# Dummy products on TensorE in two places of a hybrid decoder layer: 14 before the state part, 8 before the second output group

## The chip, the cores and the metric

The kernel runs on the 8 cores of one Trainium2 chip, in two dies of four (cores 0 to 3, 4 to 7). The metric is the device time in microseconds of the slowest core; lower is better. All cores run the same program. Core c computes the output rows of the c-th block of 128 tokens, and sees the keys and values of that block and of all before it (padded in front with zeros to 1024 tokens), so the amount of work does not depend on the core, and no core waits for another.

## The reference, cut to what matters

The layer takes x (1024 tokens by 1024 features) and 256 memory tokens, and adds to x the normed output of three head groups: an mLSTM (4 heads of 128), a stick-breaking attention (4 heads of 64) and a cross-attention into the memory (4 heads of 64).

```python
h = rmsnorm(x, g_pre)
u = h @ w_in                      # 1024 x 4104, split into q,k,v,o,z of the groups
qk = causal_dwconv(concat([q_m, k_m]), conv_w, conv_b)
q_m2, k_m2 = split(silu(qk), 2)
h_m = mlstm_chunkwise(q_m2, k_m2, v_m, i_m + i_bias, f_m + f_bias)
y_m = sigmoid(o_m) * head_rmsnorm(h_m, g_mlstm_head) * silu(z_m)
y_s = head_rmsnorm(stick_breaking_attention(q_s, k_s, v_s), g_sb_head) * silu(z_s)
kv = rmsnorm(mem, g_mem) @ w_mem_kv
y_c = head_rmsnorm(memory_cross_attention(q_c, k_c, v_c), g_mem_head) * silu(z_c)
y = concat([y_m, y_s, y_c]) @ w_out
x = x + rmsnorm(y, g_post)
```

## The kernel before, in words

Every large product is taken in three passes of the fp32r type: each operand is a high part plus a low remainder (`whi`/`wlo` for weights, `ht[:, 0]`/`ht[:, 1]` for the tokens), and high by high, high by low and low by high are summed in one PSUM bank, over 8 tiles of 128 features (24 products of a group). Weights come in panels of 256 columns (1 MB each): SyncE issues the DMA, ScalarE writes the high part (`high`), VectorE the low part (`low`, L1229), TensorE multiplies. Small products in plain float32 (state, scores, transposes) stand between them.

Each engine has one queue whose order is written out by hand; semaphores join them. No planner reorders anything. TensorE's order in the stretch that the change touches is:

- `half_tile(0, 0)` to `half_tile(3, 0)`: the keys of the four mLSTM heads, first 512 tokens (24 products of 128x512 each, through `product`, L528). VectorE and ScalarE run a convolution of 4 taps and a SiLU over each (`conv_scale` L1367 to L1373, `conv_taps` L1383, `conv_gate` L1392, ScalarE's part in `conv_first` and `conv_sigmoid`).
- `half_tile(0, 1)`, then five waits (L820 to L824), of which `cv_out >= 2 * H` is for the gated keys of all four heads in the first half, then `turn_keys(0)` (4 transposes with the identity, L807, into bank 4), `half_tile(1, 1)`, `add_state(0)` (4 float32 products, L814), `turn_keys(1)`, the transposes of the gates (L832), `half_tile(2, 1)`, and so on with tiles of keys, states and the gate columns `o_m` and `z_m` in turn, until the products with the state (L871) release VectorE's chain for the mLSTM output.
- The output product in three column groups, `output(0)` to `output(2)`, each first with the early features (stick-breaking and memory heads, `OUT_EARLY`, 12 products), later with the late ones (mLSTM heads, `OUT_LATE`, 12 products). Group 0 has 512 columns, groups 1 and 2 have 256. Ahead of `output(1)` TensorE waits for `ns_first` and for the low part of the last weight panel `out3`, which VectorE writes in the midst of its chain for the mLSTM output; ahead of `output(2)` it waits for `y_m`, the end of that chain, and transposes it into bank 4 (L891). The late products wait for `yt_low`.

At the very start TensorE issues 12 products of the identity with itself (L584) before any data is there. A product of plain float32 shows as two MATMUL records in the trace, a transpose as one.

Of the kernel before, what the change touches and what calls it, by code (L numbers as in the profile page):

```python
# [29 lines left out]
P = 128  # L30
# [8 lines left out]
H = 4  # L39
# [71 lines left out]
def hybrid_block(nc, x, x_t, gate_in, mem, mem_t, params, w_in, w_keys, w_gate, w_mem, w_out, g_head,  # L111
                 g_post, out):
    with ExitStack() as ctx:
        def sem(name):
            return ctx.enter_context(nc.semaphore(name))
# [11 lines left out]
        def place(reg, name, shape, dt=F32):  # L127
            n = size[dt]
            for d in shape[1:]:
                n *= d  # L130
            t = nc.alloc_sbuf_tensor_at(name, shape, dt, offset=reg["at"])
            reg["at"] += -(-n // 64) * 64
            assert reg["at"] <= reg["end"], name
            return t
# [117 lines left out]
        ident = place(r_c, "ident", [P, P])  # L252
# [25 lines left out]
        def bank(b, n=HALF, off=0, parts=P):  # L278
            return ps[0:parts, b * HALF + off:b * HALF + off + n]
# [30 lines left out]
        z_done, k_ready, b_ready, a_ready, t_done, t_copied, av_done, os_ready = (sem(n) for n in (  # L310
            "z_done", "k_ready", "b_ready", "a_ready", "t_done", "t_copied", "av_done", "os_ready"))
# [193 lines left out]
        def _(pe):  # L505
# [6 lines left out]
            def wait_low(name):  # L512
                pe.wait_ge(w_lo, PANEL_NO[name])

            def open_group(name):
                before = [n for n in GROUPS[:G[name]] if BANK[n] == BANK[name]]
                if before:

                    pe.wait_ge(*released(before[-1]))
                return BANK[name]  # L520
# [10 lines left out]
            def features(name, panel, a, tok, first=0, end=3 * KT, src=htp):  # L531

                if first == 0:
                    open_group(name)
                    wait_high(panel)
                b, w = BANK[name], slot_of(panel)[::2]
                last = product(bank(b, tok.stop - tok.start), lambda i, k: w[i][:, k, P * a:P * a + P],
                               lambda j, k: src[j][:, k, tok], WEIGHTS_STAY, (panel,), first, end)
                if end == 3 * KT:
                    last.then_inc(pj_done, 1)  # L540
                return last
# [223 lines left out]
            def half_tile(a, half):  # L765
                features(f"k_m{a}{half}", f"k_m{a // 2}", a % 2, slice(HALF * half, HALF * half + HALF))
# [43 lines left out]
            def add_state(t):  # L810
# [5 lines left out]
                                     skip_group_check=True)  # L816
                last.then_inc(kv_done, 1)

            half_tile(0, 1)
            pe.wait_ge(cv_out, 2 * H)  # L820
            pe.wait_ge(b_ready, H)
            pe.wait_ge(t_copied, 2 * H)
            pe.wait_ge(v_ready, NT)
            pe.wait_ge(ones_set, 1)  # L824
# [31 lines left out]
            for h in range(H):  # L856
                last = pe.matmul(bank(1 + h // 2, VW, VW * (h % 2)), sq[:, P * h:P * h + P], values_of(OWN)[:, h, :],
                                 start=True, stop=True)
# [17 lines left out]
            def output(n, passes, first):  # L876
                b = BANK[f"out{n}"]
                for m, (i, j, k) in enumerate(passes):
                    move = (htp[j][:, k, 0:HALF] if n == 0 else htp[j][:, k, 2 * PW:3 * PW] if n == 2
                            else wp[j][:, SLOT_OF["out3"], k, :])  # L880
                    y = ytp_early[i][:, k - H, :] if k >= H else ytp_late[i][:, k, :]
                    last = pe.matmul(bank(b, HALF if n == 0 else PW), y, move,  # L882
                                     start=(first and m == 0), stop=(not first and m == len(passes) - 1))
                return last

            for n in range(3):
                if n == 2:

                    pe.wait_ge(y_m, 1)
                    for m in range(H):  # L890
                        last = pe.transpose(bank(4, P, P * m), gates[:, P * m:P * m + P], ident[:, :])  # L891
                    last.then_inc(yt_done, 1)
                open_group(f"out{n}")
                if n == 1:
                    pe.wait_ge(ns_first, 1)
                if n == 1:
                    wait_low("out3")
                else:
                    pe.wait_ge(out_lo, 3 if n else 2)
                output(n, OUT_EARLY, True)  # L900
# [762 lines left out]
```

## Time and profile before

| | us |
|---|---|
| device time, median of 3 runs (lowest, highest) | 258.19 (257.58, 258.5) |
| device time of the profiled execution | 257.96 |
| its span on the slowest core (core 7) | 256.2 |
| spans of the eight cores | 248.3 to 256.2 |
| TensorE busy on core 7 | 236.2 (92%) |
| VectorE busy on core 7 | 172.1 (67%) |
| ScalarE busy on core 7 | 119.0 (46%) |

The span goes from the first to the last instruction of a core; the profiled execution's own time holds 1.8 us more than that. PE is TensorE, DVE VectorE, ACT ScalarE. A timeline row is the start of a run of instructions, its length, engine, line, operation, what it writes and reads, the shapes, the number of records, and in brackets the time in which the engine stood idle before it and what released it. The clock columns are the clock that was granted to TensorE as a share of its full 2.4 GHz; 0.50 is 1.2 GHz.

### The profile page before, as it was taken

What the parts mean: (1) busy time and instruction counts of PE and PEld (TensorE: products, weight loads), DVE (VectorE), ACT (ScalarE), POOL (GpSimd) and SP (SyncE); (2) the same over time, 40 slices, a digit from 0 to 9 for tenths busy, and PEclk for the clock granted to TensorE, in tenths of its full rate; (3) what the DMA queues carried; (4) which work ended last, traced back from release to release, by engine and by line L of the source; (5) the groups of instructions that cost most, each with busy time, mean ns of one, the idle gap of its engine ahead of it and who ended that gap; (6) DMA issues with size and microseconds to landing.
All of it is one profiled execution on the core that took longest, in us unless ns stands there. A gap on an engine that the chain in (4) does not pass through costs nothing.

```text
span 256.2 us, 3560 instructions; the slowest of 8 cores (248.3 to 256.2 us)
## 1 busy us (share of the span) xinstructions
PE 236.2 (92%) x1443; PEld 208.8 (81%) x1443; DVE 172.1 (67%) x267; ACT 119.0 (46%) x164; POOL 2.9 (1%) x19
## 2 busy tenths in 40 slices
PE   7799999999899799979899999999579999999691
PEld 7488899999789787868788978988368889999491
DVE  1459632999996815689885035899969758479723
ACT  3457562585685197335314143455185432723112
POOL 4000000000000000000000000000000000000000
PEclk9999999999999999999999999999978888888887
DMA  5999659997346310021040299340812206733002
GB/s 138 326 299 338 220 181 295 313 331 249 114 164 203 86 43 0 0 97 69 0 164 3 84 274 258 124 164 0 277 53 66 97 0 190 223 110 138 0 0 82
DMA packets 11983, 36.99 MB, mean 144 GB/s; under 512 B 1216, under 2 KB 6336, under 8 KB 9664
## 3 DMA queue, kind: packets, MB, share of 16 engines
q1 hardware_dynamic: 11536, 36.48, 44.6%
q10 hardware_dynamic: 432, 0.29, 0.5%
q8 instruction: 11, 0.18, 0.3%
q14 instruction: 4, 0.03, 0.0%
HBM read 35.20 MB, written 0.52 MB: 139 GB/s over the span
## 4 chain that ended last, share of the span: by engine, by line
PE 55%; DVE 28%; DMA 7%; ACT 6%; issue 2%; DVEq 0%; ACTq 0%
PE ps L528 33%; PE ps L588 7%; DVE wlo L1229 6%; DMA braw<-in_w_in 4%; DVE k_m L1383 3%; DMA wraw<-in_w_keys 3%; PE ps L882 3%; PE ps L814 3%; DVE blo L1229 2%; DVE keep L1398 2%; PE ps L807 1%; ACT k_m L911 1%; DVE mt L1275 1%; PE ps L732 1%; DVE ks_low L1335 1%
## 5 line engine op out<-in xcount | busy, mean ns | idle before, releaser
L528 PE MATMUL ps<-whi,ht 128*128 128x256 f32 (+1 forms) x240 | 45.4, 342 | 0.0
L911 ACT ACTIVATE whi<-wraw 128x2048 fp32r<-128x2048 f32 (+1 forms) x23 | 31.9, 1388 | 22.8 <-DMA wraw<-in_w_in 12.2
L1229 DVE TENSOR_TENSOR wlo<-wraw,whi 128x2048 fp32r<-128x2048 f32 x15 | 34.3, 2285 | 10.6 <-ACT whi L911 10.2
L528 PEld LDWEIGHTS ps<-whi,ht 128*128 128x128 f32 x240 | 37.3, 196 | 4.8 <-issue 0.5
L528 PE MATMUL ps<-ht,whi 128*128 128x512 f32 x128 | 33.6, 420 | 0.4 <-ACT whi L911 0.4
L528 PEld LDWEIGHTS ps<-ht,whi 128*128 128x128 f32 x128 | 25.7, 205 | 6.0 <-issue 0.8
L528 PE MATMUL ps<-wlo,ht 128*128 128x256 f32 (+1 forms) x120 | 23.8, 342 | 1.4 <-DVE wlo L1229 1.4
L528 PEld LDWEIGHTS ps<-wlo,ht 128*128 128x128 f32 x120 | 18.9, 196 | 3.8 <-DVE wlo L1229 1.6
L1383 DVE SCALAR_TENSOR_TENSOR k_m<-k_in,pt,k_m 128x512 f32<-128x512 f32 x24 | 18.0, 750 | 2.6 <-ACT k_m L911 2.0
L588 PE MATMUL ps<-ht,whi 128*128 128x512 f32 x64 | 17.0, 396 | 1.6 <-ACT whi L911 1.0
L528 PE MATMUL ps<-vhi,ht 128*128 128x264 f32 x128 | 17.0, 285 | 0.0
L911 ACT ACTIVATE k_m<-k_in,pt 128x512 f32<-128x512 f32 x8 | 6.5, 815 | 22.1 <-DVE halo L1373 14.3
L1208 DVE SCALAR_TENSOR_TENSOR ht<-x_raw,pt,ht 128x1024 fp32r<-128x1024 f32 (+1 forms) x9 | 10.5, 1165 | 9.2 <-ACT ht L911 9.1
L528 PEld LDWEIGHTS ps<-vhi,ht 128*128 128x128 f32 x128 | 16.4, 189 | 0.2
L528 PE MATMUL ps<-ht,wlo 128*128 128x512 f32 x64 | 16.4, 400 | 0.0
L588 PEld LDWEIGHTS ps<-ht,whi 128*128 128x128 f32 x64 | 11.7, 188 | 5.1 <-ACT whi L911 1.2
L528 PEld LDWEIGHTS ps<-ht,wlo 128*128 128x128 f32 x64 | 12.5, 195 | 2.6
L1201 DVE SCALAR_TENSOR_TENSOR nat<-nat 128x1024 f32<-128x1024 f32 x5 | 6.1, 1221 | 8.7 <-DMA nat<-in_x 8.7
L911 ACT ACTIVATE ht<-x_raw,pt 128x1024 fp32r<-128x1024 f32 (+1 forms) x9 | 9.5, 1051 | 3.9 <-DMA x_raw<-in_x_t 3.2
L1398 DVE TENSOR_TENSOR_SCAN keep<-keep 128x1024 f32<-128x1024 f32 x4 | 9.1, 2284 | 2.6 <-ACT keep L911 2.6
L911 ACT ACTIVATE k_in<-k_m 128x512 f32<-128x512 f32 x8 | 5.1, 633 | 11.1 <-DVE k_m L1383 11.1
L911 ACT ACTIVATE nat<-nat 128x1024 f32<-128x1024 f32 x5 | 5.3, 1062 | 9.1 <-DMA nat<-in_x 8.2
(259 smaller groups left out, 395.6 us busy)
## 6 DMA issues: line engine op xcount, KB each, us to landing
wraw<-in_w_in SPq DMA_DIRECT2D x12, 1024.0 KB, 6.4
nat<-in_x SPq DMA_DIRECT2D x4, 1024.0 KB, 9.2
x_raw<-in_x_t SPq DMA_DIRECT2D x7, 512.0 KB, 13.2
x_raw<-in_w_out SPq DMA_DIRECT2D x3, 1024.0 KB, 9.5
wraw<-in_w_mem_kv SPq DMA_DIRECT2D x2, 1024.0 KB, 12.9
braw<-in_w_in SPq DMA_DIRECT2D x2, 1024.0 KB, 7.0
vraw<-in_w_in SPq DMA_DIRECT2D x1, 1024.0 KB, 17.1
m_raw<-in_mem_t SPq DMA_DIRECT2D x1, 1024.0 KB, 13.1
```

What stands on the lines that cost most here:

```text
L528: last = pe.matmul(dst, stat(i, k), move(j, k), start=(n == 0), stop=(n == 3 * KT - 1))
L588: return pe.matmul(bank(BANK[f"k_s{half}{a}"]), wp[i][:, slot, k, P * a:P * a + P], htp[j][:, k, tok], start=(k == 0 and i == 0 and j == 0 ...
L732: last = pe.transpose(bank(6, P, P * i), beta[:, c:c + P], ident[:, :])
L807: last = pe.transpose(bank(4, P, P * h), k_m[:, h, P * t:P * t + P], ident[:, :])
L814: last = pe.matmul(bank(5 + h // 2, VW, VW * (h % 2)), kw[:, t % 2, h, :], values_of(t)[:, h, :], start=(t == 0 and h % 2 == 0), stop=(t = ...
L882: last = pe.matmul(bank(b, HALF if n == 0 else PW), y, move, start=(first and m == 0), stop=(not first and m == len(passes) - 1))
L911: return act.activation(dst, src, f, **kwargs)
L1201: chain(dve.scalar_tensor_tensor(out=src, in0=src, scalar=1.0, in1=src, op0=ALU.mult, op1=ALU.mult, accum_out=ssx[:, t:t + 1]))
L1208: dve.scalar_tensor_tensor(out=ht[:, 1, k, t0:t1], in0=x_raw[:, k, t0:t1], scalar=pt[:, PT_GPRE + k:PT_GPRE + k + 1], in1=ht[:, 0, k, t0:t ...
L1229: dve.tensor_tensor(lo, raw, hi.bitcast(F32), ALU.subtract).then_inc(w_lo, 1)
L1383: ins = dve.scalar_tensor_tensor(out=dst, in0=src[:, HALO - back:HALO - back + width], scalar=w, in1=dst, op0=ALU.mult, op1=ALU.add)
L1398: chain(dve.tensor_tensor_scan(keep[:, S - 1::-1], keep[:, S - 1::-1], keep[:, S - 1::-1], 1.0, ALU.mult, ALU.bypass))
```

## The change

Two runs of products of the identity with itself are added to TensorE's queue. They write the first 128 columns of bank 4 and nobody reads the result. Before the first run the wait for `b_ready` moves ahead of it, since bank 4 held stick-breaking scores. Nothing else is changed, on any engine.

```diff
+            def keep_up(n):
+
+                for _ in range(n):
+                    pe.matmul(bank(4, P), ident[:, :], ident[:, :], start=True, stop=True)
+
             half_tile(0, 1)
+            pe.wait_ge(b_ready, H)
+            keep_up(14)
             pe.wait_ge(cv_out, 2 * H)
-            pe.wait_ge(b_ready, H)
             pe.wait_ge(t_copied, 2 * H)
             pe.wait_ge(v_ready, NT)
             pe.wait_ge(ones_set, 1)
@@
                 open_group(f"out{n}")
                 if n == 1:
+                    keep_up(8)
                     pe.wait_ge(ns_first, 1)
                 if n == 1:
                     wait_low("out3")
```

## Rows read from the trace of the kernel before

**Rows 1.** Some of the cores: span and mean granted TensorE clock

```profile
core 1: 253.6 us, clock 0.960
core 6: 255.5 us, clock 0.941
core 7: 256.2 us, clock 0.948
```

**Rows 2.** Waits of TensorE on core 7: total us, times, longest

```profile
PE ps L807 <- DVE k_m L1392: 4.5, 1, 4.5
PE ps L528 <- DVE wlo L1229: 1.4, 1, 1.4
```

**Rows 3.** Timeline of TensorE, core 7, around the first long stand

```profile
187.09 0.66 PE L807 MATMUL ps<-ident,k_m 128*128 128x128 f32 x4 [4.50 <-DVE k_m L1392]
187.50 5.51 PE L528 MATMUL ps<-ht,whi 128*128 128x512 f32 x16
...
194.68 1.22 PE L814 MATMUL ps<-vm,kw 128*128 128x129 f32 x8
```

**Rows 4.** Stretches of core 7: PE, PEld, DVE, ACT, POOL busy, PEclk, DMA share, GB/s

```profile
16.00:180.00 164.00, 159.20 (x1025) 140.39 (x1024) 114.10 (x182) 83.26 (x117) 0.00 (x0) 1.00 0.48 153
84.00:88.00 4.00, 2.64 (x21) 2.42 (x20) 3.97 (x7) 0.00 (x0) 0.00 (x0) 1.00 0.60 133
187.00:188.00 1.00, 0.92 (x6) 0.82 (x7) 0.03 (x1) 0.96 (x3) 0.00 (x0) 0.84 0.06 20
191.00:192.00 1.00, 1.00 (x6) 0.82 (x5) 0.71 (x2) 1.00 (x2) 0.00 (x0) 0.96 0.00 0
194.00:195.00 1.00, 1.00 (x7) 0.88 (x6) 1.00 (x1) 0.36 (x1) 0.00 (x0) 0.96 0.00 0
196.00:232.00 36.00, 36.00 (x225) 33.84 (x224) 25.61 (x33) 14.87 (x13) 0.00 (x0) 0.81 0.41 137
```

**Rows 5.** Timeline of TensorE, core 2, the later key tile and the scores

```profile
196.10 3.88 PE L528 MATMUL ps<-ht,whi 128*128 128x512 f32 x16
...
201.64 1.06 PE L814 MATMUL ps<-vm,kw 128*128 128x129 f32 x8
...
216.43 1.05 PE L849 MATMUL ps<-q_m,k_m 128*128 128x128 f32 x8
217.32 0.60 PE L807 MATMUL ps<-ident,k_m 128*128 128x128 f32 x4
```

**Rows 6.** Waits of VectorE on core 7 between 187 and 234 us

```profile
DVE k_in L1369 <- PE ps L528: 3.7, 2, 2.7
DVE kw L1512 <- PE ps L807: 1.5, 3, 0.9
```

**Rows 7.** Core 6: its stretches and its timeline around the first stand

```profile
183.50:186.00 2.50, 0.00 (x0) 0.00 (x0) 1.77 (x3) 0.98 (x2) 0.00 (x0) 0.50 0.00 0
196.00:232.00 36.00, 36.00 (x225) 33.84 (x224) 25.73 (x32) 14.80 (x13) 0.00 (x0) 0.81 0.40 143
186.41 1.12 PE L807 MATMUL ps<-ident,k_m 128*128 128x128 f32 x4 [5.72 <-DVE k_m L1392]
187.18 5.21 PE L528 MATMUL ps<-ht,whi 128*128 128x512 f32 x16
...
194.05 1.06 PE L814 MATMUL ps<-vm,kw 128*128 128x129 f32 x8
```

**Rows 8.** Timeline of TensorE, core 7: end of `output(0)`, second stand

```profile
237.47 0.43 PE L882 MATMUL ps<-ht,yt_early_hi 128*128 128x512 f32 x1
239.65 0.39 PE L882 MATMUL ps<-whi,yt_early_hi 128*128 128x256 f32 x1 [1.74 <-DVE wlo L1229]
...
242.31 0.75 PE L891 MATMUL ps<-ident,gates 128*128 128x128 f32 x4 [0.80 <-DVE gates L1591]
```

**Rows 9.** Core 1, second stand: timeline, then stretches with their granted clock

```profile
235.66 0.36 PE L882 MATMUL ps<-whi,yt_early_hi 128*128 128x256 f32 x1 [2.27 <-DVE wlo L1229]
237.00:243.00 6.00, 5.38 (x23) 4.87 (x22) 1.93 (x6) 0.60 (x1) 0.00 (x0) 0.50 0.00 0
```

## The prediction

> **What bounds the kernel now.** I read the spans of all cores first [rows 1]. The slowest is core 7 with 256.2 us, core 6 is 0.7 us behind it with 255.5, and the best of the others is 1's 253.6. The profiled execution took 257.96 us, 1.76 more than the span of core 7, and the median of the runs is 258.19, 0.23 above it. So I work on core 7's span, add 1.76 and then 0.23.
>
> The page gives TensorE 92% of the span on core 7, so I went to its waits [rows 2]. The longest is 4.5 us, before `turn_keys(0)`, for the last gated keys of VectorE. The timeline shows this stand ending at 187.09 and the second one, 1.74 us ahead of `output(1)`, ending at 239.65 [rows 3, 8]. The stands themselves are not what the change can shorten: TensorE waits there for VectorE, whose work is untouched. What it can change is the clock after them. The stretches of core 7 show 1.00 for 16 to 180 us, and no fall after the stand of 1.4 us inside 84 to 88; after the 4.5 us one the mean of 187 to 188 is 0.84, so the clock went to 0.50 at 187.7 ((1 - 0.84) / 0.5 = 0.32 us before 188), and 0.96 in 191 to 192 puts its return at 191.1 [rows 2, 4]. That is 3.4 us of 1.2 GHz, all of it with TensorE busy.
>
> Then there is a third level. From 194.8 us (0.96 in 194 to 195) core 7 is granted 0.81 to the end, and core 6 the same; core 1 is not slowed so and still ends at 253.6 [rows 1, 4, 7]. This is the main unknown of the case.
>
> **First run, 14 products.** Price of one: four float32 products of 128 columns take 217.32 - 216.43 = 0.89 us on core 2 at full clock, 0.222 us each [rows 5]. 14 take 3.1 us. They begin where `half_tile(0, 1)` ends, at 187.09 - 4.50 = 182.6 [rows 3], and end at 185.7, so 1.4 us before the transposes can go: they delay nothing. Their cover is the stand; where a core's stand is shorter than 3.1 us they would delay the rest by the difference, and if the clock were at 0.81 already they would take 14 x 0.27 = 3.8 us. The moved wait for `b_ready` is for scores long finished; it costs nothing. Bank 4 is idle there, and no other engine or queue has an instruction more.
>
> What it gives. The remaining stand is 1.4 us, like the one in 84 to 88 after which the clock stayed at 1.00 [rows 4]. So I take it that the clock does not fall on core 7. Two ways to the size: 3.4 us at half clock are 1.7 us of work; or by the tiles, the 24 products behind the stand took 194.68 - 187.50 = 7.18 us against 201.64 - 196.10 = 5.54 for the same tile on core 2 at full clock, 1.64 us, and a few hundredths on the four transposes [rows 3, 5]. I take 1.7.
>
> Does it reach the end? VectorE could become the bound. In 187 to 234 it waits 3.7 us for TensorE's key tiles and 1.5 us for its transposes [rows 6], of which 2.7 in one piece, before the last key tile. A TensorE 1.7 us earlier eats into that and leaves about 1 us in the longest, so the order of who waits is kept, and TensorE remains without idle time in 196 to 232, where it was busy for all 36.00 us [rows 4]. Behind that the chain goes through the state products to VectorE's mLSTM output and the late products, all moved as one. So 1.7 us come through.
>
> The 0.81 level can change this by a little. If it starts at the same moment, the 1.7 us gained stand for work that would have run at 0.81: 1.7 / 0.81 = 2.1. If it starts as much earlier as the clock now returns earlier (3.4 us), 3.4 x 0.19 = 0.65 us of work is lost again and (1.7 - 0.65) / 0.81 = 1.3 is left. I take 1.7, between both.
>
> **Second run, 8 products.** On core 7 at 0.81, 8 x 0.27 = 2.2 us from the end of `output(0)` at 237.47 + 0.27 = 237.7 to 239.9 [rows 8]. `output(1)` began at 239.65, so it is pushed by 0.25 us. Behind it TensorE stood 0.80 us for VectorE's `gates` [rows 8], so this is hidden and 0.55 of that cover is left. No gain either: core 7 had no fall to 0.50 at this stand. On a core at full clock it is another matter: core 1 stood 2.27 us, then ran at 0.50 for the whole of 237 to 243 with 5.38 us busy [rows 9], up to 2.7 us of work lost, part of it beside VectorE's chain. There 8 x 0.222 = 1.8 us leave a stand of 0.5, and the fall should go: 0 to 2.7 us, I take 2.0, but on a core that isn't the last as long as cores 6 and 7 are at 0.81. So 0 for the sum.
>
> **Sum.** Core 7: 256.2 - 1.7 = 254.5. Core 6 must follow, since it is only 0.7 us behind. Its stand was 5.72 us, its clock was already at 0.50 in 183.5 to 186, and the tile took 194.05 - 187.18 = 6.87 us, 1.33 over 5.54; the four transposes took 0.77 against some 0.35 at full clock, so 1.75 in all [rows 5, 7]. With the clock kept it ends at 253.8 and core 7 decides: 254.5 + 1.76 + 0.23 = 256.5.
>
> **Rivals.** *One slow core keeps its fall.* On core 6 the 14 products leave 5.72 - 3.1 = 2.6 us of stand [rows 7], more than the 2.27 after which core 1 fell [rows 9] and nearly twice the 1.4 after which core 7 did not [rows 4]. If it falls at the end of that stand, core 6 keeps its 1.75 us and its 255.5: 257.5, no change by the bound below. For it: the stands differ from core to core by over 1 us, and only one slow core has to fall. Against: core 7 stood 4.5 us and its clock was still full at 187.5, so the moment of the fall is partly luck. It gives 257.5 to 258.3.
>
> *The 0.81 level is not reached, or on fewer cores.* It came 3.7 us after the clock's return on core 7, and not in 164 us of nearly unbroken work before it [rows 4]; if the leap from standing to full work sets it off, products in the stand soften the leap. Then core 1 is last: 253.6 - 1.6 - 2.0 = 250.0, or 252.0 as a device time; with a later start only, anything up to 255.5. Against: nothing shows the cause.
>
> *The 0.81 level comes before the stand (the slower side).* The 14 products are more work for the array, and the half clock with it goes away, which was a rest of 3.4 us. Each us by which the level starts earlier takes 0.19 us of work, 0.23 us of time. The gain of 1.7 / 0.81 = 2.1 us is used up at 9 us earlier, at 186, and the kernel is slower by 0.3% at 12.5 us earlier, at 182, where the first stand begins. At 170 it would be 261. Against: from 16 to 180 us the clock was 1.00 with TensorE busy 159.20 of 164.00 us [rows 4], so density alone did not bring it.
>
> The Trainium skill (TensorE: Matmul & The Clock Gate, Part 1) states for this that a current limiter holds a die at 13/16 of the clock once three of its cores run dense matmuls, and as long as they do. That would set the level in early and for all; the trace shows the 0.81 but 164 us of dense work at 1.00 ahead of it, so rule and row part there. The same section says that all-zero operands do not trip the limiter; a product of the identity is nearly all zeros, which speaks for the added products being harmless. By the rule taken whole, both kernels would run at 0.81 alike and the change would save nothing at the second stand.
>
> **How the numbers follow.** Median-to-median differences of under 0.3% (0.8 us) cannot be told from no change here; the bounds are 257.4 and 259.0. The forecast case (the fall goes on both slow cores, 255.9 to 257.2) gets 0.43. A kept fall gets 0.24, almost all of it inside the bounds. The missing or later 0.81 gets 0.19, the earlier one 0.14. So faster 0.62, same 0.24, slower 0.14. The range goes from 254.0, which leaves out the deeper half of the third case, to 259.0, which leaves out most of the last: about 0.2 outside.
>
> **What would show it.** Right: on cores 6 and 7 the granted clock stays at 1.00 through the first stand and the tile behind it takes about 5.5 us; 28 MATMUL records of `ident` end 1 to 3 us before the transposes; VectorE's waits for TensorE in the following 45 us shrink by about 1.7; the 16 records of the second run push `output(1)` by at most 0.3 us on a core at 0.81, and the wait for `gates` takes it up; cores at full clock lose their second fall. Wrong: 0.50 again behind the first stand on the slowest core (first rival), a start of 0.81 before 186 us (third), none at all (second), a first run that ends after VectorE's last gated keys, or a new idle stretch of TensorE for `kw` or the key tiles, which would mean that VectorE took the gain.

## The result, and the profile after

The changed kernel took 254.62 us (median of 13 runs, 253.01 to 257.11), the kernel before, run beside it, 257.58 (13 runs, 256.31 to 259.04). The ratio is 0.9888 (95% interval 0.9855 to 0.9921): 2.9 us faster, interval 2.0 to 3.7, against a forecast of 1.7. The profiled execution took 253.6 us. The runs of before that lay beside it have a median 0.6 us lower than the three which the forecast started from; the difference of the two kernels is what counts. Ratios, here and below, leave out runs in which one die was held at a lower clock; medians and lowest and highest times are of all runs.

Spans and granted clocks of the cores after, against [rows 1]:

```profile
core 5: 251.9 us, clock 0.977
core 6: 249.8 us, clock 0.981
core 7: 250.2 us, clock 0.976
```

Core 5 is now last. Cores 6 and 7 are no longer behind: their mean clocks went from 0.941 and 0.948 to 0.981 and 0.976. Core 1 went from 253.6 to 248.2.

The timeline of TensorE on core 0 around the first stand, against [rows 3]; L822 is the line of the added products:

```profile
184.02 3.29 PE L822 MATMUL ps<-ident 128*128 128x128 f32 x28
188.21 0.66 PE L807 MATMUL ps<-ident,k_m 128*128 128x128 f32 x4 [0.90 <-DVE k_m L1399]
188.62 3.91 PE L528 MATMUL ps<-ht,whi 128*128 128x512 f32 x16
...
194.18 1.06 PE L814 MATMUL ps<-vm,kw 128*128 128x129 f32 x8
```

28 records are 14 products, over in 3.3 us; 0.90 us of stand is left, and the 24 products of the tile behind it take 194.18 - 188.62 = 5.56 us. It was 7.18 on core 7 before. The transposes on core 5, the last core, and two stretches of it (its length, then busy time of PE, PEld, DVE, ACT, POOL, granted clock, DMA share, GB/s):

```profile
187.26 0.66 PE L807 MATMUL ps<-ident,k_m 128*128 128x128 f32 x4 [2.91 <-DVE k_m L1399]
188.00:191.00 3.00, 3.00 (x9) 2.33 (x8) 2.56 (x6) 1.89 (x4) 0.00 (x0) 0.50 0.00 0
216.00:219.00 3.00, 3.00 (x26) 3.00 (x25) 1.81 (x3) 1.83 (x2) 0.00 (x0) 0.87 0.80 245
```

Here 14 products left 2.91 us of stand, the clock fell to 1.2 GHz, and the core paid the old price. Its mean of 0.87 in 216 to 219 is a short spell at 0.81; before, the level held to the end on cores 6 and 7.

The 0.81 level is not gone from this profile. All eight cores have a spell of it that begins between 54 and 59 us and lasts 6.7 to 15.1 us, long before the added products, and in the middle of dense work. Core 0 (same columns):

```profile
18.00:54.00 36.00, 35.93 (x240) 32.93 (x239) 21.96 (x36) 20.82 (x33) 0.00 (x0) 1.00 0.85 271
58.00:73.00 15.00, 14.39 (x97) 13.69 (x96) 14.05 (x30) 8.90 (x15) 0.00 (x0) 0.81 0.50 175
```

The profile of the kernel before has no such spell. So the spans of the two profiles differ by more than the change.

The second stand on core 1, against [rows 9]: timeline, then its stretch behind the stand:

```profile
230.03 1.95 PE L822 MATMUL ps<-ident 128*128 128x128 f32 x16
232.46 0.35 PE L888 MATMUL ps<-whi,yt_early_hi 128*128 128x256 f32 x1 [0.48 <-DVE wlo L1236]
...
235.50:243.00 7.50, 7.50 (x51) 6.70 (x49) 1.81 (x3) 2.35 (x7) 0.00 (x0) 1.00 0.01 2
```

The stand shrank from 2.27 to 0.48 us and the clock is 1.00 to the end, where it was 0.50 for six microseconds.

And who waits for whom: VectorE's wait for the key tiles on core 0 between 187 and 234 us, against [rows 6] (total us, times, longest):

```profile
DVE k_in L1376 <- PE ps L528: 0.3, 1, 0.3
```

It is 0.3 us on every core but core 5, which fell and has 1.9. Before, cores 1 to 3 at full clock had 1.9 and core 7 had 3.7. So at full clock the wait shrank by the 1.6 us that TensorE gained, and 0.3 is left of it, not about 1 as the prediction had it: it took the slack from core 7's 2.7 us, which was a wait for a TensorE at 0.81.

**Where the time went.** I cut the last 70 us of each core into a first part and a tail, which do not depend on when the core got there: the first part from VectorE's `cf` product, soon after the gated keys, to the transposes of the mLSTM output, the tail from these to the end of the span. For core 0 after, the first part is between these two rows:

```profile
189.31 0.17 DVE L1528 TENSOR_TENSOR cf<-l,r 128x8 f32<-128x8 f32 x1 [1.16 <-ACT l L918]
237.04 0.66 PE L897 MATMUL ps<-ident,gates 128*128 128x128 f32 x4 [1.01 <-DVE gates L1598]
```

| us | before | after |
|---|---|---|
| `cf` to transposes, full clock but for the fall behind the stand | 49.3 (cores 1 to 3), 50.1 to 50.3 (0, 4, 5) | 47.7 (cores 0 to 3) |
| the same, with the 0.81 level | 54.0, 54.1 (cores 6, 7, to the end) | 48.3 to 48.4 (cores 4, 6, 7, a short spell), 50.0 (core 5, the fall and a short spell) |
| tail: transposes to end of span | 13.5 to 14.0 (0, 2, 3, 6, 7), 15.2 to 15.3 (1, 4, 5) | 13.1 to 13.5 (all) |

A core that keeps its clock throughout takes 47.7 + 13.1 = 60.8 us for the two parts. The six cores of before without the 0.81 level took 62.9 to 65.5, so 2.1 to 4.7 us more, 3.4 in the mean; cores 6 and 7, with the level, took 68.0.

### The profile page after: what moved, and what is told of

Same layout as the page of the kernel before. It is cut to its first block, busy times and chain, and to the rows that moved or that the text cites. A ratio compares the mean times of both kernels' runs of the same rounds, so it can differ in the third digit from the quotient of the medians.

```text
span 251.9 us, 3648 instructions; the slowest of 8 cores (248.2 to 251.9 us)
## 1 busy us (share of the span) xinstructions
PE 235.9 (94%) x1487; PEld 209.2 (83%) x1487; DVE 171.8 (68%) x267; ACT 119.1 (47%) x164; POOL 2.9 (1%) x19
## 4 chain that ended last, share of the span: by engine, by line
PE 57%; DVE 24%; DMA 9%; ACT 4%; issue 2%; SPq 1%; DVEq 0%; ACTq 0%
PE ps L528 40%; DVE wlo L1236 6%; DMA x_raw<-in_x_t 5%; DMA wraw<-in_w_in 4%; PE ps L588 4%; PE ps L888 3%; DVE k_m L1390 3%; PE ps L814 2%; DVE keep L1405 2%; ACT whi L918 1%; PE ps L732 1%; PE ps L807 1%; DVE ks_low L1342 1%; SPq L393 1%; ACT k_m L918 1%
## 5 line engine op out<-in xcount | busy, mean ns | idle before, releaser
L528 PE MATMUL ps<-whi,ht 128*128 128x256 f32 (+1 forms) x240 | 44.7, 338 | 0.0
L528 PEld LDWEIGHTS ps<-whi,ht 128*128 128x128 f32 x240 | 36.6, 191 | 4.7 <-issue 0.5
L528 PE MATMUL ps<-ht,whi 128*128 128x512 f32 x128 | 32.4, 408 | 0.0
L528 PEld LDWEIGHTS ps<-ht,whi 128*128 128x128 f32 x128 | 24.8, 197 | 5.2
L588 PE MATMUL ps<-ht,whi 128*128 128x512 f32 x64 | 17.4, 400 | 0.9 <-ACT ht L918 0.7
L528 PE MATMUL ps<-ht,wlo 128*128 128x512 f32 x64 | 15.8, 389 | 0.0
L588 PEld LDWEIGHTS ps<-ht,whi 128*128 128x128 f32 x64 | 11.8, 192 | 4.7 <-issue 1.5
L918 ACT ACTIVATE vm<-ps,rsx 128x512 f32<-128x512 f32 x8 | 5.5, 689 | 10.4 <-PE ps L528 10.4
## 6 DMA issues: line engine op xcount, KB each, us to landing
x_raw<-in_x_t SPq DMA_DIRECT2D x7, 512.0 KB, 13.3
```

Source lines behind the costliest of these rows:

```text
L528: last = pe.matmul(dst, stat(i, k), move(j, k), start=(n == 0), stop=(n == 3 * KT - 1))
L588: return pe.matmul(bank(BANK[f"k_s{half}{a}"]), wp[i][:, slot, k, P * a:P * a + P], htp[j][:, k, tok], start=(k == 0 and i == 0 and j == 0 ...
L918: return act.activation(dst, src, f, **kwargs)
```

## The experiments

The main question is how the gain divides over the first run, the second run and the 0.81 level: the first part took 4.7 us longer on cores 6 and 7 than on cores 1 to 3. To follow that level in runs without a trace I count the runs in which two neighbouring cores (0 and 1, 2 and 3, 4 and 5, 6 and 7) both have a mean clock under 0.96, all runs of a kernel included. A mean clock also holds the falls to 0.50, so this is a rough sign of the level, and the table at the end of this section shows how rough. Each kernel is compared with the kernel before on the same chip.

**Only the first run of products.**

```diff
-                    keep_up(8)
+                    keep_up(0)
```

> Only the 14 products at the first stand, none at the second. Theory A (each run of products saves the fall of the clock behind its own stand): in the time from the first key transposes to the second stand a core saves 1.6 us (47.8 to 46.2) or 2.4 (48.6 to 46.2) if its residual stand is under 2.4 us; the tail from the last gate transposes to the end of the span stays as before, 13.5 us on some cores and 15.2 on others. Since the slowest core tends to be one with the long tail, the time is 1.5 to 2.0 us under before. Theory B (the second run is worth nothing for the slowest core, as predicted): equal to the changed kernel, 3 us under before. Theory C (the gain is only fewer spells at the 0.81 clock): no steady gain in either segment, and a time that scatters around before.

254.29 us (253.47 to 257.55, 12 runs), ratio 0.9914 (0.9859 to 0.9970), 2.2 us faster. Such pairs in 1 of 12 runs, against 22 of 29 of the kernel before. The first part is 47.7 to 47.8 us on cores 0 to 5. Cores 6 and 7 kept the fall, behind stands of 2.60 and 1.97 us, and took 49.3. All cores but core 1 show 0.50 behind the second stand, core 6 for the longest. Core 6 at the first stand, and its clock behind each:

```profile
186.06 0.66 PE L807 MATMUL ps<-ident,k_m 128*128 128x128 f32 x4 [2.60 <-DVE k_m L1399]
188.00:191.00 3.00, 3.00 (x9) 2.33 (x8) 2.68 (x6) 1.94 (x3) 0.00 (x0) 0.52 0.00 0
236.00:243.00 7.00, 6.48 (x25) 5.87 (x26) 1.16 (x3) 0.60 (x1) 0.00 (x0) 0.57 0.00 0
```

Its tail is 16.2 us, core 7's 14.4, on the other cores 13.3 to 13.7, against 13.1 with both runs. So the second stand costs 0.2 to 0.6 us on six cores, 1.3 on core 7 and 3.1 on core 6, and these two were the last of the chip, 252.4 and 252.7.

**Only the second run of products.**

```diff
-            keep_up(14)
+            keep_up(0)
```

> Only the 8 products at the second stand. Theory A: the first segment stays at 47.8 to 48.7 us with the half clock behind the first stand, the tail goes to 13.1 us on all cores: 0.4 to 0.6 us less on the cores that recovered quickly before, 2.1 less on the others; time 1 to 1.5 us under before. Theory B (as predicted, worth nothing while cores at 0.81 decide): same as before within 0.3%. Theory C: same as before, or better by chance.

256.78 us (254.85 to 259.06, 12 runs), ratio 0.9992 (0.9929 to 1.0055): no change that can be measured. The tail is 13.1 to 13.2 us on every core, so the fall behind the second stand is gone. The first part is still 49.1 to 50.2 us, and pairs at the low level appear in 5 of 12 runs. Core 0 behind the first stand:

```profile
189.00:191.00 2.00, 2.00 (x7) 1.71 (x7) 1.34 (x3) 1.80 (x4) 0.00 (x0) 0.50 0.03 8
```

So its mechanism works core by core (Theory A), while its worth for the slowest core was not seen (the prediction's 0). The interval leaves room for up to 1.8 us, and the medians, which mix executions with and without the level, lie 2.0 apart (258.78 and 256.78).

**Both, on the same chip.** The changed kernel unaltered.

> The changed kernel once more, on the same chip as the runs with one half, to compare with them: 2.5 to 3.3 us under before. Theory A: about the sum of the gains of its halves, 1.5 to 2.0 and 1 to 1.5. Theory B: the same as the first half alone.

254.54 us (253.19 to 258.37, 12 runs), ratio 0.9876 (0.9832 to 0.9921). Pairs in 2 of 12 runs. First part 47.7 to 47.8 us on all eight cores, tail 13.1. Against the first run alone the ratio is 0.4% lower, but the intervals overlap: some 1 us for the second run by the middle values, and not told apart from 0.

The same executions once more, only those without a pair under 0.96:

| kernel | median, us | executions |
|---|---|---|
| before | 257.44 | 7 of 29 |
| second run only | 256.11 | 7 of 12 |
| first run only | 253.96 | 11 of 12 |
| both | 254.28 | 10 of 12 |

The groups are small and were picked after the fact. Still, the changed kernel is 3.2 us under before where neither shows a pair (by the means 3.3, with a 95% interval of 2.1 to 4.8 when the executions are resampled). The gain does not need the 0.81 level to go away.

**20 products at the first stand.**

```diff
-            keep_up(14)
+            keep_up(20)
```

> 20 products instead of 14 at the first stand (8 at the second): 20 x 0.222 = 4.4 us of cover. In the kernel before the stands were 3.1 to 5.7 us long. Theory A: the cores whose stand was over 5.3 us with 14 products left 2.3 us and more and still fell; with 20 none does. But cores with a stand under 4.4 us begin their transposes up to 1.3 us late. If the last core is one that used to keep its fall, 0.3 to 0.6 us under the changed kernel; if it is one with a short stand, as much over it. Rival (a late start is covered by VectorE, which is busy without idle time for 20 us after the stand): the late start costs nothing and the time is at or under that of the changed kernel.

253.79 us (251.02 to 255.59, only 6 runs), ratio 0.9896 (0.9784 to 1.0008). Again:

> 20 and 8 products once more, since the first measurement had only few runs (ratio 0.990, interval 0.978 to 1.001). Theory A: no core keeps its fall, cores with a stand under 4.4 us begin up to 1.3 us late: within 0.7 us of the changed kernel, to either side, and no pair of cores at 0.81 in 12 runs.

254.94 us (251.65 to 256.64, 6 runs), ratio 0.9877 (0.9769 to 0.9984). No fall behind the stand on any core of either profile, no pair in 12 runs; but the first part is 48.4 to 48.9 us on the cores whose products outlasted the stand, 0.6 to 1.2 more than 47.7. In the total the late starts and the falls avoided cannot be told apart. The rival, that a late start is free, is wrong.

**28 and 16 products.**

```diff
-            keep_up(14)
+            keep_up(28)
...
-                    keep_up(8)
+                    keep_up(16)
```

> 28 products at the first stand and 16 at the second, to find the price where the cover ends. 28 x 0.222 = 6.2 us against stands of 3.1 to 5.7: the key transposes start 0.5 to 3.1 us late. 16 x 0.222 = 3.55 against 2.27: output(1) starts 1.3 late, of which 1.0 is covered by the wait for the gates. Theory A (TensorE sets the end after the stand): 1.5 to 2.5 us over the changed kernel, 0.5 to 1.5 under before. Rival (VectorE has no idle time for 20 us behind the stand, a late start of TensorE costs little): within 0.7 us of the changed kernel.

255.32 us (253.0 to 279.3, 12 runs), ratio 0.9934 (0.9879 to 0.9988), some 0.5% over the changed kernel. Core 0:

```profile
189.09 0.60 PE L807 MATMUL ps<-ident,k_m 128*128 128x128 f32 x4
...
237.89 0.65 PE L897 MATMUL ps<-ident,gates 128*128 128x128 f32 x4
```

No bracket stands behind the transposes, so TensorE itself is late at both places. From the start of the key transposes to that of the mLSTM output it is 237.89 - 189.09 = 48.80 us, and 237.04 - 188.21 = 48.83 in the changed kernel: the 8 extra products at the second place cost nothing, the wait for the gates took them up, as the prediction had it for its quarter of a microsecond. The tails are 13.1 to 13.3. All the loss is at the first place, where the first part grew from 47.7 to between 48.5 and 50.7 us.

**Products of real data.** One fp32r product of tokens each, instead of the identity with itself.

```diff
-            def keep_up(n):
+            def keep_up(n, tok):
...
-                    pe.matmul(bank(4, P), ident[:, :], ident[:, :], start=True, stop=True)
+                    pe.matmul(bank(4), htp[0][:, H, PRIOR:S], htp[0][:, H, tok], start=True, stop=True)
...
-            keep_up(14)
+            keep_up(14, slice(HALF, S))
...
-                    keep_up(8)
+                    keep_up(8, slice(0, HALF))
```

> The same 14 and 8 places, but each added product is one fp32r product of real tokens, 128 by 128 x 512 columns, in place of the float32 identity with itself: about the same time (14 x 0.217 = 3.0 us, 8 x 0.217 = 1.7), dense data. So far a pair of cores (4 and 5, or 6 and 7) stood at a mean clock under 0.96, both of them, in most runs of the kernel before and in few of the changed one. Theory A (the 0.81 spell is set off by the leap from standing to full work; filling the stand prevents it, whatever fills it): as the changed kernel, 2.5 to 3.3 us under before, such pairs in at most 3 of 12 runs. Rival (it is set off by the load itself, which the nearly empty identity spares): pairs in half of the runs and more, and the time 1 to 2 us over that of the changed kernel.

253.38 us (252.4 to 254.92, 6 runs), ratio 0.9850 (0.9769 to 0.9932), and no pair in 6 runs, against 10 of 17 of the kernel before beside it. Core 6, the products and the transposes behind them:

```profile
182.47 3.33 PE L822 MATMUL ps<-ht 128*128 128x512 f32 x14
188.95 1.09 PE L807 MATMUL ps<-ident,k_m 128*128 128x128 f32 x4 [3.15 <-DVE k_m L1399]
```

The same 3.3 us of cover at the same place, full of dense data, did not bring the 0.81 level, so these runs speak against the rival (the load itself sets it off). They are few, and no profile taken on this chip or on that of the first three experiments shows the level anywhere, so they say little on what sets it off.

**Real work in the stand.** `half_tile(1, 1)` goes ahead of the wait, the later tiles move up by one, a third of `z_m` ahead of the scores; the 8 products stay.

```diff
             half_tile(0, 1)
+            half_tile(1, 1)
             pe.wait_ge(b_ready, H)
-            keep_up(14)
             pe.wait_ge(cv_out, 2 * H)
...
             turn_keys(0)
-            half_tile(1, 1)
+            half_tile(2, 1)
             add_state(0)
...
-            half_tile(2, 1)
+            half_tile(3, 1)
             add_state(1)
             turn_keys(2)
-            half_tile(3, 1)
-            add_state(2)
-            turn_keys(3)
-
             open_group("o_m")
             columns_of("o_m", "o_m1", 1, OWN)
-            add_state(3)
+            add_state(2)
+            turn_keys(3)
             columns_of("o_m", "o_m0", 0, OWN).then_inc(pj_done, 1)
+            add_state(3)
+            open_group("z_m")
+            columns_of("z_m", "z_m0", 0, OWN, 0, KT)
```

> Instead of the 14 products, the stand is filled with work that is due anyway: half_tile(1, 1) moves ahead of the wait for the gated keys, each later tile moves up by one place, and the first third of the gate columns z_m moves ahead of the scores. The 8 products of the second stand remain. Theory A (TensorE is the bound behind the stand, and its clock needs only some work): the stand of 3 to 5.7 us goes altogether, as far as VectorE follows; in the changed kernel VectorE still waits about 4 us for TensorE between 187 and 234 us, of which 0.3 to 1.9 for the key tiles, so 1.5 to 3.5 us under the changed kernel. Rival (VectorE is the bound at once, since it is without idle time until the last key tile): new stands of TensorE for kw or the scores, a gain of under 1 us on the changed kernel, perhaps a new fall of the clock.

253.47 us (251.41 to 256.09, 6 runs), ratio 0.9848 (0.9764 to 0.9933). Again, beside the changed kernel:

> The kernel filled with real work once more, beside the changed kernel on the same chip: 47.1 us against 47.7 for the stretch from VectorE's cf to the transposes, so 0.6 us under it, no pair of cores at 0.81. A difference of up to 1 us in the times may come from what happens before the stand (the first long stand ended anywhere between 183 and 192 us on the cores of one run).

> The changed kernel a third time: 2.5 to 3.3 us under before, 47.7 us for the stretch on cores that keep their clock, 49.3 on one that falls behind a residual stand of over 2 us.

254.42 us (252.57 to 254.94, 6 runs), ratio 0.9856 (0.9789 to 0.9923), against 254.49 (253.77 to 257.26, 7 runs) and 0.9888 (0.9803 to 0.9974) for the changed kernel. It is at least as good with no product wasted at the first stand, but the two cannot be told apart. The waits of TensorE on core 0 between 184 and 232 us, from the first time it ran, say why it is not more:

```profile
PE ps L861 <- DVE sq L1558: 1.2, 1, 1.2
PE ps L855 <- DVE k_m L1397: 1.0, 1, 1.0
```

The first long stand is gone, and in its place TensorE waits for VectorE's last gated keys (L855) and its products (L861): the first part is 47.0 to 47.2 us on cores 0 to 6, 0.6 under the changed kernel. The rival was right, VectorE is the bound at once. Its other half came true as well: on core 7 the wait for the keys was 1.86 us, the clock fell behind it, the first part took 48.7, and core 7 was the last of the chip, 254.4. In the second measurement cores 0 and 1 fell at this place in the same way. Core 7 at the new fall:

```profile
217.57 1.16 PE L855 MATMUL ps<-q_m,k_m 128*128 128x128 f32 x8 [1.86 <-DVE k_m L1397]
219.00:225.00 6.00, 5.17 (x24) 4.77 (x23) 2.61 (x4) 3.88 (x3) 0.00 (x0) 0.50 0.01 1
```

The second measurement shows one thing more. Cores 4 to 7 were granted 0.81 for 15 us, from between 186 and 188 us on. Core 6:

```profile
180.00:186.00 6.00, 6.00 (x28) 4.95 (x28) 5.86 (x9) 2.24 (x3) 0.00 (x0) 1.00 0.50 131
188.00:200.00 12.00, 12.00 (x57) 10.34 (x57) 9.68 (x16) 6.96 (x8) 0.00 (x0) 0.81 0.40 143
```

No stand of TensorE had come before it: its longest wait between 95 and 188 us was 0.8 us. In the changed kernel beside it the level came on cores 6 and 7 at 217 us and lasted 15 us, with TensorE of core 6 busy for all 26.00 us from 190 to 216; these two cores were its last, 252.8 and 252.6, with mean clocks of 0.964 and 0.960.

**VectorE's work on GpSimd.** On top of that, `low_out(0)` to `low_out(2)` move from VectorE's queue to GpSimd's; in a second kernel the low part of `out3` too, with the 8 products behind `output(1)`. The edit of the first kernel, cut:

```diff
+            def low_out(i):
+                pool.wait_ge(out_hi, i + 1)
+                cs = slice(PW * i, PW * i + PW)
+                pool.tensor_tensor(ht[:, 1, :, cs], x_raw[:, :, cs], ht[:, 0, :, cs].bitcast(F32), ALU.subtract
+                                   ).then_inc(out_lo, 1)
+
+            for i in range(3):
+                low_out(i)
...
-            low_out(0)
...
-            low_out(1)
...
-            low_out(2)
```

> The kernel filled with real work (half_tile(1, 1) ahead of the wait), and the low parts of the three output panels (low_out, 2.28 us each on VectorE, two of them in its stretch without idle time) on GpSimd, which has nothing to do there. In the kernel before this one TensorE stood 1.0 us for the gated keys ahead of the scores, 1.2 for sq and 0.25 for kw: 2.5 us in all between VectorE's cf and the transposes of the mLSTM output, which took 47.1 us (47.7 in the changed kernel, 49.3 to 54.1 before). Theory A (VectorE's own work is the bound there): 44.7 to 45.5 us for this stretch, 1.6 to 2.4 us under the kernel with real work. Rival (GpSimd takes VectorE's time at the memory, or is so slow that the last of the three is late for the third output group): no gain, longer VectorE instructions, or a stand of TensorE for ht.

> As the kernel before it in this set, and the low part of the last weight panel out3 on GpSimd too; with it the second stand of TensorE has no cause, and the 8 products move behind output(1), ahead of the wait for the mLSTM output. VectorE's chain from u to the product with z_m loses 2.2 us of work but must then wait about 1.3 us for ScalarE's two functions: 0.9 us less on the path, if GpSimd is done in time: 43.8 to 44.6 us for the stretch. Rival: GpSimd's four pieces come one after the other and the last is late, then TensorE stands for wlo ahead of output(1), 0 to 2 us slower than the kernel before it in this set.

260.2 us (259.32 to 266.63, 11 runs), ratio 1.0074 (1.0036 to 1.0112), and 261.24 us (260.56 to 261.51, 6 runs), ratio 1.0128 (1.0077 to 1.0178): both slower than the kernel before. The timeline of the first, GpSimd and VectorE on core 4:

```profile
195.37 4.88 POOL L506 TENSOR_TENSOR ht<-x_raw,ht 128x2048 fp32r<-128x2048 f32 x1 [191.47 <-ACT ht L925]
195.76 4.52 DVE L1381 COPY k_in<-halo 128x4 f32<-128x4 f32 x1
223.50 4.57 POOL L506 TENSOR_TENSOR ht<-x_raw,ht 128x2048 fp32r<-128x2048 f32 x1 [14.72 <-ACT ht L925]
225.73 4.48 DVE L1243 TENSOR_TENSOR wlo<-wraw,whi 128x2048 fp32r<-128x2048 f32 x1
```

A copy of 4 elements a partition, 0.16 us elsewhere, lasts 4.52 us, to the end of GpSimd's instruction; a second one lasts 4.58. A subtraction of two operands, 2.28 us elsewhere, lasts 4.48. The rival was right: VectorE was held up for longer than it had been relieved. The Trainium skill (SBUF — State Buffer, Who interferes with whom) says of this that VectorE in its two-port modes, or with two inputs in SBUF against a GpSimd instruction that reads SBUF, needs the port pair that it shares with GpSimd, and that whoever comes second blocks. The trace agrees for the copy and the subtraction. TensorE has new waits of up to 2.5 us for `kw` and 2.3 for the keys on core 4, and the first part of the first kernel grew to between 53.1 and 54.8 us.

Pairs under 0.96 are in 10 of 11 and 6 of 6 of these runs. The new stands did not bring the 0.81 level: in both profiles it lies on cores 4 to 7 between 186 and 202 us, as it does in the kernel with real work beside them, and on core 6 of the first it had begun by 188 us, over 6 us before GpSimd's first instruction at 194.73:

```profile
188.00:201.00 13.00, 13.00 (x61) 11.18 (x61) 11.41 (x14) 6.88 (x9) 4.89 (x1) 0.81 0.34 119
```

What the new stands add to the low mean clocks are falls to 0.50 behind them, on core 6 of the second kernel two of 3.4 us.

**The 0.81 level, over all runs of the experiments and of the result.** Runs with a pair of cores under each of three mean clocks. The runs were made in three sets, each on one chip: first the two halves, both, and 20 products; then 20 products again, 28 and 16, real data and real work; then real work and the changed kernel again, and the two kernels with GpSimd.

| kernels | under 0.95 | under 0.96 | under 0.97 |
|---|---|---|---|
| before, first two sets (46 runs) | 31 | 32 | 37 |
| second run of products only (12) | 5 | 5 | 5 |
| first stand filled, in the first two sets and the result (73) | 3 | 4 | 4 |
| before, third set (16) | 7 | 14 | 16 |
| first stand filled, third set (13) | 0 | 1 | 10 |
| first stand filled, VectorE's work on GpSimd, third set (17) | 3 | 16 | 17 |

In the first two sets the difference between before and filled is large at every bound. In the third it hangs on the bound, and the profiles show spells of 15 us at 0.81 in the filled kernels. A mean clock is also lower by itself where the clock falls to 0.50 behind stands, as in the kernel before: its core 1, without any 0.81, has 0.960.

## Why the prediction was right, and which of its steps were off

The time, 254.62, is inside the range of 254.0 to 259.0, the sign is right, and the change of 2.9 us is near the 1.7 forecast. The mechanism of the first run held. The path of the sum did not: it ran over core 7 at 0.81 and gave the second run nothing, and that these came out so near the measured change is in part luck. By its steps:

- *Price of the products*: 0.222 us each was forecast, 14 in 3.1 us and 8 in 1.8. The runs of records are 3.29 and 1.95 us long, their last record's tail included. Right. Nothing else moved, and nothing was delayed on a core whose stand outlasted them. Right.
- *The clock behind the first stand*: in this profile kept with 0.44 to 2.36 us left, lost on core 5 with 2.91. The prediction wanted the products to end 1 to 3 us before the transposes; it was 1.70 us on core 6 and 0.44 on core 7. Where kept, the tile takes 5.56 us, forecast 5.54. The saving in the first part is 1.6 us (49.3 to 47.7); 1.7 was the term. Right. On cores whose clock had stayed at 0.50 for longer (0, 4, 5 before, 50.1 to 50.3) it is 2.5; the prediction did not look at these.
- *The kept fall (first rival)*: it is real. It happened on core 5, the last of the chip, and on cores 6 and 7 in the run with the first products only. But it is not set by the length of the rest alone: 2.60 and 1.97 us brought it there, and in the third run of the changed kernel core 1 fell with 1.95 us while core 3 stood 2.95 us and its tile took 5.56. What else decides was not tried.
- *VectorE as the next bound*: "leaves about 1 us" was too much, 0.3 was left. The order of who waits was kept, the 1.6 us came through.
- *The second run worth 0 for the sum*: its price was right, and that its push is taken up by the wait for the gates was confirmed with twice the number. Its worth rested on cores 6 and 7 staying last at 0.81, and they did not. On a core that had the lasting fall it saved 2.1 us (tail 15.2 to 13.1; 2.0 was taken), on the others at full clock 0.4 to 0.6.
- *The step that was mis-sized: cores 6 and 7 at 0.81 decide, so 1.7 for the first run and 0 for the second.* The profiled execution of before had the level to the end on these two cores, and the sum was made on core 7 alone. Not every execution of before is like that: 7 of 29 in the first set and 7 of 17 in the second have no pair, and there the kernels with both runs of products or real work still gain about 3 us (257.44 to 254.28; 256.39 to 253.38 with real data, 253.47 with real work; less with 20 or 28 products, 254.94 and 255.27). What is saved at full clock is 2.1 to 4.7 us a core: 1.6 or 2.5 behind the first stand and 0.4 to 2.1 behind the second. The rival for the missing level had it so for core 1, 1.6 + 2.0. How much of the 2.9 us each run of products brings was not resolved: 2.2 for the first alone, none that can be measured for the second alone.
- *The missing or later 0.81 (second rival, 0.19)*: in the first two sets the filled kernels have the pairs far more seldom than before (4 of 73 against 32 of 46), so this case was more frequent than its chance. The level itself was not absent: cores 4 to 7 had it for 4 us at 216 us in the profile of the changed kernel, and cores 6 and 7 for 15 us in the third set.
- *The third rival (the level sets in earlier)*: the level did appear long before the stand, at 54 to 59 us on all eight cores of the changed kernel's profile, ahead of any added product, so the change cannot have brought it. It stayed for 6.7 to 15.1 us and not to the end, and the loss that this rival had priced did not come. The rule of the Trainium skill that stood beside it (TensorE: Matmul & The Clock Gate, Part 1) is that dense work on three cores of a die brings the die to 13/16 and holds it there. The first half fits these spells, which came under dense work on all cores and without a stand; the second does not, since TensorE went on working at 1.00 behind them, and core 7 of the kernel before did 164 us of dense work at 1.00 [rows 4]. Whether the identity is harmless because it is nearly all zeros was not tested: real data made no difference, but on a chip whose profiles do not show the level. By the prices of this rival a start at 170 us would give some 262 us, not the 261 in the prediction.
- *That a leap from standing to full work sets the level off*: the prediction had it as a guess, and it is refuted as the only cause by the spells with TensorE busy all the time before them. Why the long level of the kernel before became rare with the first stand filled is not shown by any run here.

## What to carry to other kernels

When TensorE stands for 2 us or more ahead of work that bounds the kernel, the stand can cost more than itself: here 1.6 to 2.5 us behind the first one and 0.2 to 3.1 behind the second, by core. Fill it, with due work if the order allows, else with idle products sized a little under the shortest usual stand. Too many of them delay the work where TensorE is the bound, here by 0.8 to 3.0 us for 14 more, and cost nothing where another wait follows. Due work moved forward can open a new stand behind it, with a fall of its own.

Judge the gain on each core between two events that do not depend on when it got there; the slowest core's total mixes it with all that happened before, such as spells at 0.81. And do not take one profile's slowest core for the one that decides in every execution.

## What the runs showed of the hardware that was not expected

- The 0.81 level comes without a stand of TensorE before it: on all eight cores of the changed kernel within 5 us of one another, for 6.7 to 15.1 us, and then goes back to 1.00 under the same work. In every profile that shows it, two neighbouring cores (0 and 1, 2 and 3, and so on) get it within 0.3 us of each other and, where it ends before the kernel does, lose it so too.
- A stand of 2.27 us was followed by 0.50 on all six cores of before that were at full clock; on cores 6 and 7, at 0.81 with 1.74 us, it was not. In all runs, stands between 1.95 and 2.95 us had both outcomes, and one of 1.86 us was followed by 0.50.
- One GpSimd instruction of 128x2048 elements (4.88 us, against 2.28 on VectorE) held up a VectorE copy of 128x4 for 4.52 us, and another stretched a VectorE subtraction of 128x2048 from 2.28 to 4.48 us.
